# Three feed-forwards, each with its up and down projections as one run of weight units

## The chip, the core and the metric

The kernel runs on one core of one Trainium2 chip. The metric is the device time of one launch in microseconds (us), the median of several runs. The engines are named as in the profile: PE is TensorE's matmul, PEld its weight load, DVE is VectorE, ACT is ScalarE, POOL is GpSimd, and SP is SyncE, which here only issues DMAs.

## The reference, cut to what matters

The program computes three transformer-like blocks in sequence on one sequence of 512 tokens with 1,024 features, all in float32. The change touches the three feed-forwards and, beside the first two, one product of the second block:

```
# first block, twice (ffn1 and ffn2), FF1 = 2816
u  = silu(x @ w_gate) * (x @ w_up)          # 1024 -> 2816
x  = x + 0.5 * (u @ w_down)                 # 2816 -> 1024, then a layer norm follows
# second block, needed only later
mod = silu(c) @ w_ada + b_ada               # 1024 -> 6144, one row
# third block, FF3 = 4096
u  = square(relu(rms_norm(x) @ w_ff1))      # 1024 -> 4096
x  = x + u @ w_ff2                          # 4096 -> 1024, then the last norm
```

Half of `mod` (24 rows of `w_ada` of 1,024 numbers on 128 partitions) is worked out beside each of the first two feed-forwards' down projections.

## The kernel before

**Numbers in two parts.** A float32 product is made of three matmuls on rounded halves. `Parts` (line 76) holds a `hi` and a `lo` tile, and `products` (line 92) gives hi·hi, hi·lo and lo·hi. Activations lie with features on the partitions and 512 tokens along the free axis. One matmul takes a 128x128 block of weights and 512 columns. So a k-block of 128 input features costs three matmuls.

**linear (line 523)** makes one projection in one Block, the construct in which each engine gets its own instruction stream; a Block ends when all engines have arrived. Weights come in units of `kg` k-blocks: 8 for an input of 1,024 or 4,096 features, 11 for 2,816. A tile of 128 output features is one unit in the up projections, two units in the down projections of 2,816 features, and four in that of 4,096. SP fetches the units into `w_ring` of `slots` places; the fetch of unit u + slots waits for `w_ready`, so until unit u is split. DVE splits a unit (`split_block`, line 644): a cast (line 648) gives hi, a subtraction (line 650, recorded as L90, the helper's line) gives lo and raises `w_ready`. There are two `w_parts` places, so the split of unit u waits until PE is done with unit u - 2 (`units_done`, kept 2 ahead by line 608). PE (line 600) waits for `w_ready` and for a free PSUM bank. Then ACT or DVE take the bank away.

The order of work on DVE in `linear` is: split all units of the next tile, then take away this tile (`body`, line 652):

```python
            def body(i, final, first=False):
                for j in range(lot):
                    if first and j == 0 and m == 1:
                        pass
                    elif j + 1 < lot:
                        split_block(i, j + 1)
                    elif not final:
                        split_block(i + 1, 0)
```

`linear` is called with hardware loops (`Fori`) or, with `unrolled=True`, written out. The up projections and the third block's down projection run in hardware loops; the down projections of the first block are written out.

**ffn (line 1008)** allocates `hidden`, then calls `linear` for the down projection with `before=up`, so that the up projection's whole Block runs in between; the first four units of the down weights (704 KB each) are fetched at the start of the up Block (`also`, line 1014). `swiglu_up` (line 806) is the up projection with gate and up tiles in turn: ACT makes the silu of the gate tile (line 819), DVE multiplies (line 826), casts to `hidden_hi` (line 830) and subtracts to `hidden_lo` (line 832). The down projection's DVE work per tile is `residual_out` (line 792): x += 0.5·tile (line 796) and the running sum for the next norm (line 147).

**Modulation (line 932)** runs beside the down projection. `place` (line 942) fetches four rows of `w_ada` (512 KB each) into `ada_ring` right before the Block. After each tile DVE multiplies four rows into `ada_sums` (lines 975 and 978); SP refills the ring two rows at a time as they are used (line 958). PE adds the partitions up with 8 matmuls per group of 8 rows (line 988, 16 passes in the profile): group 0 after tile 3, group 1 after tile 5, group 2 after the last tile. Then DVE adds the bias (line 996, `end`).

**Third block.** `relu_square_up` (line 3182) makes the up projection with a ring of two places: DVE makes relu·rstd (line 3196), ACT squares (line 3191) and rounds (line 3193), DVE subtracts (line 3201). Then a `Tally` is made (line 135: POOL clears a tile) and a second `linear` (line 3178) with a ring of four places makes the down projection: its first fetch is issued after the up Block has ended.

Of the kernel before, what the change touches and what calls it, by code (L numbers as in the profile page):

```python
# [6 lines left out]
F32 = mybir.dt.float32  # L7
# [7 lines left out]
P = 128  # L15
# [108 lines left out]
class Tally:  # L124
# [5 lines left out]
    def __init__(self, p, squares, slot=0):  # L130
# [4 lines left out]
        p.nc.gpsimd.memset(self.total, 0.0).then_inc(self.added, 1)  # L135
# [642 lines left out]

def at_block(ap, n, halves=1):

    d = ap[:, bass.ds(n, 1), :].rearrange("p a t -> p (a t)")
    return d if halves == 1 else d.rearrange("p (a t) -> p a t", a=halves)
# [23 lines left out]
def swiglu_up(p, w, x, hidden, stages, also):  # L806

    nc = p.nc
    with ExitStack() as ctx:
        room = p.sb(ctx, "room", [P, 4, T])  # L810
        silu, product = room[:, 0:2, :], room[:, 2:4, :]
        silu_ready, multiplied, hi_written, lo_written = p.sems(
            ctx, "silu_ready", "multiplied", "hi_written", "lo_written")

        def act_out(act, i, j, n, psum, bank_free):
            if j % 2:
                return

            nc.scalar.activation(silu[:, j // 2, :], psum, ACT.Silu).then_inc(silu_ready, 1)

        def dve_out(dve, i, j, n, psum, bank_free):
            if j % 2 == 0:
                return
            pair, t = i * 2 + j // 2, j // 2
            dve.wait_ge(silu_ready, pair + 1)
            nc.vector.tensor_tensor(product[:, t, :], silu[:, t, :], psum, ALU.mult).then_inc(multiplied, 1)
            dve.wait_ge(multiplied, pair + 1)
            dve.sem_inc(bank_free[j - 1], 1)
            dve.sem_inc(bank_free[j], 1)
            nc.vector.tensor_copy(at_block(hidden.hi, pair), product[:, t, :]).then_inc(hi_written, 1)  # L830
            dve.wait_ge(hi_written, pair + 1)
            nc.vector.tensor_tensor(at_block(hidden.lo, pair), product[:, t, :],
                                    at_block(hidden.hi, pair).bitcast(F32), ALU.subtract).then_inc(lo_written, 1)

        linear(p, "up", w, DB, 2 * FF1 // P, x, act_out=act_out, dve_out=dve_out, stages=lambda c: stages(c, room[:]),
               also=also)
# [95 lines left out]
class Modulation:  # L932
# [9 lines left out]
    def place(self, ctx):  # L942
        p, nc = self.p, self.p.nc
# [3121 lines left out]
```

## Time and profile before

| | us |
|---|---|
| Time, median of 3 runs (lowest to highest) | 3932.45 (3930.39 to 3935.6) |
| Span of the profiled execution, first to last instruction | 3929.5 |
| First feed-forward: first up matmul, first down matmul, last down matmul starts | 18.65, 266.08, 391.06 |
| Second feed-forward, the same | 764.25, 1012.89, 1138.19 |
| Third feed-forward, the same | 3548.38, 3736.05, 3912.37 |

The profile gives no time of its own execution other than the span. The span lies 2.95 us under the median of the runs and 0.9 us under the lowest of them; what lies around the span is start and end of the launch. In the timeline a row has the start in us, the duration in us, the engine, the line, and in brackets the engine's idle time before the instruction and who ended it. Matmuls are pipelined: one is shown as 0.39 us long, but the next one starts 0.227 us after it.

### The profile page before, as it was taken

Reading aid. Unit: us, or ns where it says so; the run is one execution under the profiler, and the core shown is the slowest. Engines: PE = TensorE matmul, PEld = TensorE weight load, DVE = VectorE, ACT = ScalarE, POOL = GpSimd, SP = SyncE. Lnnn points to the kernel's source line nnn. Section 1 sums busy time; section 2 is a strip of 40 time slices with the busy share of each in tenths; the row PEclk is TensorE's granted clock in tenths of the full one; section 3 lists DMA queues with packets and bytes.
Section 4 is the critical chain, followed back from the end, with each engine's and each line's share of the span. In section 5 each row is a group of like instructions: output and inputs, shape, how many; then the busy total and the mean of one; then the engine's idle time right before and its main releaser. Section 6 shows DMA issues by size and latency. Waiting matters only on the chain. (4 is left out here: it accounts for less than half of the span.)

```text
span 3929.5 us, 49677 instructions
## 1 busy us (share of the span) xinstructions
PE 3642.0 (93%) x18733; PEld 3149.0 (80%) x18733; DVE 2580.7 (66%) x4179; ACT 1156.6 (29%) x1992; POOL 351.8 (9%) x285
## 2 busy tenths in 40 slices
PE   8999888899989997999999989999989989789998
PEld 7878665588756685899999989999968949677786
DVE  4556685655556666598999868888866546656544
ACT  2100223211014232133678843333332113402200
POOL 0000001000000020012213212323200000000000
PEclk9999999999999998999999999999989989899999
DMA  4324310233341102168889889999922211022232
GB/s 156 96 82 173 110 36 22 93 96 97 137 148 60 37 1 76 59 206 290 291 294 323 307 298 356 350 355 353 330 95 91 62 34 54 1 86 92 84 113 75
DMA packets 201103, 591.13 MB, mean 150 GB/s; under 512 B 23360, under 2 KB 81600, under 8 KB 198976
## 3 DMA queue, kind: packets, MB, share of 16 engines
q1 hardware_dynamic: 164048, 454.34, 34.7%
q0 software_dynamic: 36864, 134.23, 9.5%
q8 instruction: 121, 1.98, 0.2%
q14 instruction: 70, 0.57, 0.0%
HBM read 536.07 MB, written 52.43 MB: 150 GB/s over the span
## 5 line engine op out<-in xcount | busy, mean ns | idle before, releaser
L90 DVE TENSOR_TENSOR w_lo<-w_ring,w_hi 128x1024 fp32r<-128x1024 f32 (+1 forms) x336 | 424.5, 1263 | 11.5
L90 DVE TENSOR_TENSOR split_lo<-expert_tiles,split_hi 128x1024 fp32r<-128x1024 f32 x256 | 312.8, 1222 | 135.6 <-ACT split_hi L3057 92.8
L648 DVE CAST w_hi<-w_ring 128x1024 fp32r<-128x1024 f32 (+1 forms) x272 | 194.1, 714 | 304.2 <-PE banks L600 288.0
L600 PE MATMUL banks<-x_hi,w_hi 128*128 128x512 f32 x896 | 353.2, 394 | 25.9 <-DVE x_lo L90 24.7
L2729 PE MATMUL up_ps<-h_hi,split_hi 128*128 128x384 f32 x1024 | 351.3, 343 | 14.7 <-DVE split_lo L90 12.5
L3043 PE MATMUL out_ps<-w_hi,split_hi 128*128 128x384 f32 x1024 | 343.7, 336 | 9.8 <-DVE w_lo L90 9.7
L600 PE MATMUL banks<-x_lo,w_hi 128*128 128x512 f32 x896 | 351.4, 392 | 0.0
L600 PE MATMUL banks<-x_hi,w_lo 128*128 128x512 f32 x896 | 351.2, 392 | 0.0
L2729 PE MATMUL up_ps<-h_hi,split_lo 128*128 128x384 f32 x1024 | 344.6, 337 | 0.0
L2729 PE MATMUL up_ps<-h_lo,split_hi 128*128 128x384 f32 x1024 | 344.5, 336 | 0.0
L3043 PE MATMUL out_ps<-w_lo,split_hi 128*128 128x384 f32 x1024 | 343.2, 335 | 0.0
L3043 PE MATMUL out_ps<-w_hi,split_lo 128*128 128x384 f32 x1024 | 343.2, 335 | 0.0
L600 PE MATMUL banks<-hidden_hi,w_hi 128*128 128x512 f32 x608 | 240.1, 395 | 20.1 <-DVE w_lo L90 20.1
L600 PE MATMUL banks<-hidden_lo,w_hi 128*128 128x512 f32 x608 | 239.0, 393 | 0.0
L600 PE MATMUL banks<-hidden_hi,w_lo 128*128 128x512 f32 x608 | 238.7, 393 | 0.0
L3057 ACT ACTIVATE split_hi<-expert_tiles 128x1024 fp32r<-128x1024 f32 x128 | 135.7, 1060 | 330.5 <-PE out_ps L3043 324.4
L600 PEld LDWEIGHTS banks<-x_hi,w_hi 128*128 128x128 f32 x896 | 169.6, 189 | 68.8 <-issue 16.9
L2459 POOL DMA_INDIRECT gathered<-peer_u_rows,expert_ids x128 | 147.3, 1151 | 694.3 <-DVE gathered L2466 407.6
L2729 PEld LDWEIGHTS up_ps<-h_hi,split_hi 128*128 128x128 f32 x1024 | 194.4, 190 | 17.6 <-DVE split_lo L90 17.4
L3043 PEld LDWEIGHTS out_ps<-w_hi,split_hi 128*128 128x128 f32 x1024 | 193.2, 189 | 11.2 <-DVE split_lo L90 10.9
L600 PEld LDWEIGHTS banks<-x_hi,w_lo 128*128 128x128 f32 x896 | 169.8, 189 | 35.7
L600 PEld LDWEIGHTS banks<-x_lo,w_hi 128*128 128x128 f32 x896 | 169.8, 190 | 34.3
(638 smaller groups left out, 7731.7 us busy)
## 6 DMA issues: line engine op xcount, KB each, us to landing
expert_tiles<-peer_u SPq DMA_DIRECT2D x128, 512.0 KB, 5.1
expert_tiles<-peer_v SPq DMA_DIRECT2D x128, 512.0 KB, 5.6
w_ring<-w_in SPq DMA_DIRECT2D x104, 512.0 KB, 3.6
w_ring<-ffn_up SPq DMA_DIRECT2D x88, 512.0 KB, 3.6
w_ring<-w_ff SPq DMA_DIRECT2D x64, 512.0 KB, 3.8
ada_ring<-w_ada SPq DMA_DIRECT2D x48, 512.0 KB, 6.1
peer_acts<-act_ring SPq DMA_DIRECT2D x128, 192.0 KB, 5.5
peer_gates<-staging SPq DMA_DIRECT2D x12, 2048.0 KB, 10.9
```

Source lines behind the costliest of these rows:

```text
L90: return nc.vector.tensor_tensor(self.lo[at], value, self.hi[at].bitcast(F32), ALU.subtract)
L600: last = nc.tensor.matmul(banks[:, j, s, 0:n], a[:, u % 2, k, :], b[:, g * kg + k, x_from + c:x_from + c + n], start=(g == 0 and k == 0 an ...
L648: nc.vector.tensor_copy(w_parts.hi[:, u % 2], ring[:, u % slots]).then_inc(hi_ready, 1)
L2459: return self.p.nc.gpsimd.indirect_dma_start(self.ring[:, u, :], None, table, bass.IndirectOffsetOnAxis(ap=self.ids[:, j:j + 1], axis=0)) \
L2729: last = nc.tensor.matmul(up_ps[:, n % 3, 0:DENSE], a[:, n % 2, k, :], b[:, k, P:T], start=(k == 0 and part_ == 0), stop=(k == DB - 1 and ...
L3043: last = nc.tensor.matmul(out_ps[:, b, P:T], a[:, n % 2, b * P:b * P + P], r[:, n % 2, :], start=(n == 0 and part == 0), stop=(n == NKEYS ...
L3057: nc.scalar.activation(v.hi[:, n % 2, :], slot(n), ACT.Copy).then_inc(v_hi_ready, 1)
```

## The change

All three feed-forwards get a function `feed_forward` that makes up and down in one Block. The units of both are numbered through: first one unit per up tile, then the pieces of the 8 down tiles. A down piece has at most 8 k-blocks (`DOWN_PIECE`): 2,816 features are cut into pieces of 7, 7 and 8, and 4,096 features into four of 8. There is one `w_ring` (four places, two in the third block), one set of four PSUM banks, and everything is written out without hardware loops. PE waits for the up tiles it needs at the first down tile only (`hidden_written`). On DVE the split of one next unit goes ahead of each unit's take-away. The modulation's ring and sums lie where `x_parts` lay, so its first four rows are fetched only after the last up unit is done; later four rows are fetched together, once per tile; the rows of a tile are multiplied ahead of the tile's take-away; the sums by PE come after tiles 2, 4 and 6, and the bias is added ahead of the last tile's take-away. In the third block the squares go through `tally.total` in place of `hidden.lo`, and POOL clears the sums inside the Block.

```diff
+DOWN_PIECE = 8
+def feed_forward(p, w1, nb1, w2, kb2, x, hidden_written, hidden, act_up, dve_up, dve_down, stages, also=None, beside=None,
+                 slots=RING, pool_beside=None):
+    nc = p.nc
+    LOT = 4
+    cuts = -(-kb2 // DOWN_PIECE)
+    starts = [kb2 * i // cuts for i in range(cuts + 1)]
+    pieces = [(a, b - a) for a, b in zip(starts, starts[1:])]
+    ups, tiles = nb1, nb1 + DB
+    units = ups + DB * cuts
+    def tile_of(u):
+        return u if u < ups else ups + (u - ups) // cuts
+    def piece_of(u):
+        return (0, DB) if u < ups else pieces[(u - ups) % cuts]
+    def begins(u):
+        return u < ups or (u - ups) % cuts == 0
+    def ends(u):
+        return u < ups or (u - ups) % cuts == cuts - 1
+    with ExitStack() as ctx:
+        ring = p.sb(ctx, "w_ring", [P, slots, DOWN_PIECE, P])
+        landed = p.sems(ctx, *[f"w_landed{u}" for u in range(slots)])
+        bank_free = p.sems(ctx, *[f"bank_free{j}" for j in range(LOT)])
+        hi_ready, w_ready, units_done = p.sems(ctx, "hi_ready", "w_ready", "units_done")
+        def fetch(u):
+            at, size = piece_of(u)
+            source = w1[u] if u < ups else w2[tile_of(u) - ups, :, at:at + size, :]
+            nc.sync.dma_start(ring[:, u % slots, 0:size, :], source).then_inc(landed[u % slots], 16)
+        for u in range(slots):
+            fetch(u)
+            if also is not None and u in also:
+                also[u]()
+        front = stages(ctx)
+        w_parts = Parts(p, ctx, "w", [P, 2, DOWN_PIECE, P])
+        banks = p.ps(ctx, "banks", [P, LOT, 512])
+        if beside is not None:
+            beside.place_sums(ctx)
+        block = ctx.enter_context(nc.Block())
+        @block.sync
+        def _(sp):
+            for u in range(units):
+                if u + slots < units:
+                    sp.wait_ge(w_ready, u + 1)
+                    fetch(u + slots)
+                if beside is not None and u > ups:
+                    if u == ups + 1:
+                        sp.wait_ge(units_done, ups)
+                    beside.sync(sp, u - ups - 1, cuts)
+        if pool_beside is not None:
+            block.gpsimd(pool_beside)
+        @block.tensor
+        def _(pe):
+            for stage in front:
+                stage.tensor(pe)
+            for u in range(units):
+                n, (at, size) = tile_of(u), piece_of(u)
+                pe.wait_ge(w_ready, u + 1)
+                if begins(u) and n >= LOT:
+                    pe.wait_ge(bank_free[n % LOT], n // LOT)
+                if n == ups:
+                    pe.wait_ge(hidden_written, at + size)
+                moving = x if u < ups else hidden
+                for k in range(size):
+                    if u == 0:
+                        pe.wait_ge(front[-1].lo_ready, k + 1)
+                    for part, (a, b) in enumerate(w_parts.products(moving)):
+                        last = nc.tensor.matmul(banks[:, n % LOT, :], a[:, u % 2, k, :], b[:, at + k, :],
+                                                start=(begins(u) and k == 0 and part == 0),
+                                                stop=(ends(u) and k == size - 1 and part == 2))
+                last.then_inc(units_done, 1)
+                if beside is not None and n >= ups and ends(u):
+                    beside.tensor(pe, n - ups)
+        @block.scalar
+        def _(act):
+            for stage in front:
+                stage.scalar(act)
+            for n in range(ups):
+                act_up(act, n, banks[:, n % LOT, :], bank_free, units_done)
+        @block.vector
+        def _(dve):
+            def split(u):
+                size = piece_of(u)[1]
+                dve.wait_ge(landed[u % slots], 16 * (u // slots + 1))
+                if u >= 2:
+                    dve.wait_ge(units_done, u - 1)
+                nc.vector.tensor_copy(w_parts.hi[:, u % 2, 0:size], ring[:, u % slots, 0:size]).then_inc(hi_ready, 1)
+                dve.wait_ge(hi_ready, u + 1)
+                w_parts.rest(nc, (slice(None), u % 2, slice(0, size)), ring[:, u % slots, 0:size]).then_inc(w_ready, 1)
+            for stage in front[:-1]:
+                stage.vector(dve)
+            front[-1].vector(dve, lambda: split(0), lambda: split(1))
+            for u in range(units):
+                if 1 < u + 1 < units:
+                    split(u + 1)
+                n = tile_of(u)
+                if not ends(u):
+                    continue
+                if n < ups:
+                    dve_up(dve, n, banks[:, n % LOT, :], bank_free, units_done)
+                    continue
+                if beside is not None:
+                    beside.vector(dve, n - ups)
+                dve.wait_ge(units_done, u + 1)
+                dve_down(dve, None, n % LOT, n - ups, banks[:, n % LOT, :], bank_free)
...
+def swiglu(p, w1, w2, x, hidden, room, residual, stages, also, beside):
+    silu, product = room[:, 0:2, :], room[:, 2:4, :]
+    silu_ready, multiplied, hi_written, lo_written = p.sems(None, "silu_ready", "multiplied", "hi_written", "lo_written")
+    def act_up(act, n, psum, bank_free, units_done):
+        if n % 2:
+            return
+        act.wait_ge(units_done, n + 1)
+        nc.scalar.activation(silu[:, n // 2 % 2, :], psum, ACT.Silu).then_inc(silu_ready, 1)
+    def dve_up(dve, n, psum, bank_free, units_done):
+        if n % 2 == 0:
+            return
+        pair, t = n // 2, n // 2 % 2
+        dve.wait_ge(units_done, n + 1)
+        dve.wait_ge(silu_ready, pair + 1)
+        nc.vector.tensor_tensor(product[:, t, :], silu[:, t, :], psum, ALU.mult).then_inc(multiplied, 1)
+        dve.wait_ge(multiplied, pair + 1)
+        dve.sem_inc(bank_free[(n - 1) % 4], 1)
+        dve.sem_inc(bank_free[n % 4], 1)
+        nc.vector.tensor_copy(hidden.hi[:, pair, :], product[:, t, :]).then_inc(hi_written, 1)
+        dve.wait_ge(hi_written, pair + 1)
+        hidden.rest(nc, (slice(None), pair, slice(None)), product[:, t, :]).then_inc(lo_written, 1)
+    feed_forward(p, w1, 2 * FF1 // P, w2, FF1 // P, x, lo_written, hidden, act_up, dve_up, residual, stages, also, beside)
...
     def place(self, ctx):
-        p, nc = self.p, self.p.nc
+        p = self.p
         self.acc = p.sb(ctx, "ada_sums", [P, 3, D])
         self.ring = p.sb(ctx, "ada_ring", [P, ADA_RING, D])
-        self.sums = p.ps(ctx, "mod_sums", [P, 3 * DB])
         self.landed = p.sems(ctx, *[f"ada_landed{u}" for u in range(ADA_RING)])
         self.multiplied, self.summed, self.mod_ready = p.sems(ctx, "multiplied", "summed", "mod_ready")
-        for r in range(ADA_RING):
-            self.fetch(nc.sync, r)
-        return []
+    def place_sums(self, ctx):
+        self.sums = self.p.ps(ctx, "mod_sums", [P, 3 * DB])
     def fetch(self, queue, r):
         g, k = 3 * self.half + r // DB, r % DB
         queue.dma_start(self.ring[:, r % ADA_RING, :], self.p.dram["w_ada"][k, :, g * D:g * D + D]) \
             .then_inc(self.landed[r % ADA_RING], 16)
-    def sync(self, sp, i, u):
-        first = (4 * i + u) * 2
-        for r in range(first, first + 2):
+    def sync(self, sp, i, cuts):
+        if i == 0:
+            for r in range(ADA_RING):
+                self.fetch(sp, r)
+        done = min(ADA_ROWS, 4 * (i // cuts))
+        before = min(ADA_ROWS, 4 * ((i - 1) // cuts)) if i else 0
+        for r in range(before, done):
             if r + ADA_RING < ADA_ROWS:
                 sp.wait_ge(self.multiplied, r + 1)
                 self.fetch(sp, r + ADA_RING)
-    def vector(self, dve, i, j):
+    def vector(self, dve, n):
         nc = self.p.nc
-        first = (2 * i + j) * 4
-        for r in range(first, min(first + 4, ADA_ROWS)):
+        for r in range(4 * n, min(4 * n + 4, ADA_ROWS)):
             g, k = r // DB, r % DB
             dve.wait_ge(self.landed[r % ADA_RING], 16 * (r // ADA_RING + 1))
             row, at, c = self.ring[:, r % ADA_RING, :], self.acc[:, g, :], self.p.silu_c[:, k:k + 1]
...
                 dve.wait_ge(self.multiplied, r)
                 ins = nc.vector.scalar_tensor_tensor(out=at, in0=row, scalar=c, in1=at, op0=ALU.mult, op1=ALU.add)
             ins.then_inc(self.multiplied, 1)
-    def tensor(self, pe, i):
-        for g in range(i - 1, i):
-            if g < 0:
-                continue
-            pe.wait_ge(self.multiplied, DB * g + DB)
-            for k in range(DB):
-                last = self.p.nc.tensor.matmul(self.sums[:, g * DB + k:g * DB + k + 1], self.acc[:, g, k * P:k * P + P],
-                                               self.p.ones[:, 0:1], start=True, stop=True)
-            last.then_inc(self.summed, 1)
+        if n == DB - 1:
+            self.end(dve)
+    def tensor(self, pe, n):
+        if n not in (2, 4, 6):
+            return
+        g = n // 2 - 1
+        pe.wait_ge(self.multiplied, DB * g + DB)
+        for k in range(DB):
+            last = self.p.nc.tensor.matmul(self.sums[:, g * DB + k:g * DB + k + 1], self.acc[:, g, k * P:k * P + P],
+                                           self.p.ones[:, 0:1], start=True, stop=True)
+        last.then_inc(self.summed, 1)
...
+        def ffn(w1, w2, prepare, tally, beside, fetch_x=None):
+                with ExitStack() as c2:
+                    x_parts = Parts(p, c2, "x", [P, DB, T])
+                    end = p.at
+                beside.place(c)
+                p.sb(c, "fill", [P, (end - p.at) // 4])
+                room = p.sb(c, "room", [P, 4, T])
+                swiglu(p, w1, w2, x_parts, hidden, room, residual_out(p, x, 0.5 / ALPHA, tally),
+                       lambda c3: prepare(c3, x_parts, room[:]), {} if fetch_x is None else {0: fetch_x}, beside)
...
+def relu_square(p, w1, w2, x, hidden, tally, sums, residual, stages):
+    relu_done, squared, rounded, lo_written = p.sems(None, "relu_done", "squared", "rounded", "lo_written")
+    def act_up(act, n, psum, bank_free, units_done):
+        act.wait_ge(relu_done, n + 1)
+        nc.scalar.activation(tally.total, tally.total, ACT.Square).then_inc(squared, 1)
+        act.wait_ge(squared, n + 1)
+        nc.scalar.activation(hidden.hi[:, n, :], tally.total, ACT.Copy).then_inc(rounded, 1)
+    def dve_up(dve, n, psum, bank_free, units_done):
+        dve.wait_ge(units_done, n + 1)
+        nc.vector.scalar_tensor_tensor(out=tally.total, in0=psum, scalar=0.0, in1=tally.scratch,
+                                       op0=ALU.max, op1=ALU.mult).then_inc(relu_done, 1)
+        dve.wait_ge(relu_done, n + 1)
+        dve.sem_inc(bank_free[n % 4], 1)
+        dve.wait_ge(rounded, n + 1)
+        hidden.rest(nc, (slice(None), n, slice(None)), tally.total).then_inc(lo_written, 1)
+    def clear_sums(pool):
+        pool.wait_ge(rounded, FF3 // P)
+        pool.wait_ge(lo_written, FF3 // P)
+        sums.clear()
+    feed_forward(p, w1, FF3 // P, w2, FF3 // P, x, lo_written, hidden, act_up, dve_up, residual, stages,
+                 slots=2, pool_beside=clear_sums)
```

Of the lines left out, those of `Tally` split its clearing off into `clear`, and `third_block` calls `relu_square` in place of `relu_square_up` and the second `linear`.

## Rows read from the trace of the kernel before

**Rows 1.** Part 1 of the page: busy time and share of the span.

```profile
PE 3642.0 (93%) x18733; PEld 3149.0 (80%) x18733; DVE 2580.7 (66%) x4179; ACT 1156.6 (29%) x1992; POOL 351.8 (9%) x285
```

**Rows 2.** Windows: length, busy (instructions) of PE, PEld, DVE, ACT, POOL, PEclk, DMA, GB/s.

```profile
30.00:260.00 230.00, 230.00 (x1017) 190.45 (x1016) 114.81 (x145) 25.41 (x31) 0.00 (x0) 1.00 0.29 87
270.00:391.00 121.00, 121.00 (x551) 100.72 (x550) 72.67 (x66) 0.00 (x0) 0.00 (x0) 1.00 0.45 160
```

**Rows 3.** Timeline of PE at the three seams between up and down.

```profile
266.08 0.79 PE L600 MATMUL banks<-hidden_hi,w_hi 128*128 128x512 f32 x1 [5.31 <-DVE w_lo L90]
...
269.93 0.39 PE L600 MATMUL banks<-hidden_hi,w_hi 128*128 128x512 f32 x1
...
1012.89 0.79 PE L600 MATMUL banks<-hidden_hi,w_hi 128*128 128x512 f32 x1 [5.31 <-DVE w_lo L90]
...
1017.28 0.39 PE L600 MATMUL banks<-hidden_lo,w_hi 128*128 128x512 f32 x1
...
3726.17 0.39 PE L600 MATMUL banks<-h_hi,w_lo 128*128 128x512 f32 x1
3736.05 0.79 PE L600 MATMUL banks<-hidden_hi,w_hi 128*128 128x512 f32 x1 [9.49 <-DVE w_lo L90]
...
3741.22 0.40 PE L600 MATMUL banks<-hidden_hi,w_hi 128*128 128x512 f32 x1
```

**Rows 4.** Windows of 1 us behind the first seam, columns as in rows 2.

```profile
266.00:267.00 1.00, 0.92 (x2) 0.82 (x3) 0.97 (x3) 0.00 (x0) 0.00 (x0) 0.50 1.04 397
...
270.00:271.00 1.00, 1.00 (x6) 0.83 (x5) 0.00 (x0) 0.00 (x0) 0.00 (x0) 1.00 1.04 427
```

**Rows 5.** Timeline of DVE at the second and the third seam.

```profile
1007.67 0.69 DVE L826 TENSOR_TENSOR room<-room,banks 128x512 f32<-128x512 f32 x1 [6.99 <-PE banks L600]
...
1010.28 0.89 DVE L648 CAST w_hi<-w_ring 128x1408 fp32r<-128x1408 f32 x1 [0.53 <-PEq L608]
1011.21 1.62 DVE L90 TENSOR_TENSOR w_lo<-w_ring,w_hi 128x1408 fp32r<-128x1408 f32 x1
...
3728.87 0.69 DVE L3201 TENSOR_TENSOR hidden_lo<-hidden_lo,hidden_hi 128x512 fp32r<-128x512 f32 x1 [1.58 <-ACT hidden_hi L3193]
3733.96 0.69 DVE L648 CAST w_hi<-w_ring 128x1024 fp32r<-128x1024 f32 x1 [4.40 <-DMA w_ring<-w_ff]
```

**Rows 6.** Timeline of PE and DVE at the end of the first down projection.

```profile
391.29 1.84 PE L988 MATMUL mod_sums<-consts,ada_sums 128*128 128x1 f32 x16
...
392.21 0.69 DVE L147 TENSOR_TENSOR tally<-tally,x 128x512 f32<-128x512 f32 x1
393.17 0.18 DVE L996 TENSOR_TENSOR mod<-mod_sums,cols 128x24 f32<-128x24 f32 x1 [0.26 <-PE mod_sums L988]
```

**Rows 7.** Timeline of DVE, first down projection and, last two, the stage behind it.

```profile
300.57 0.68 DVE L796 SCALAR_TENSOR_TENSOR x<-banks,x 128x512 f32<-128x512 f32 x1
301.29 0.69 DVE L147 TENSOR_TENSOR tally<-tally,x 128x512 f32<-128x512 f32 x1
301.90 5.44 DVE L978 SCALAR_TENSOR_TENSOR ada_sums<-ada_ring,silu_c,ada_sums 128x1024 f32<-128x1024 f32 x4
...
316.86 0.75 DVE L975 TENSOR_SCALAR ada_sums<-ada_ring,silu_c 128x1024 f32<-128x1024 f32 x1
...
402.59 0.69 DVE L648 CAST w_hi<-w_ring 128x1024 fp32r<-128x1024 f32 x1
403.31 1.23 DVE L90 TENSOR_TENSOR w_lo<-w_ring,w_hi 128x1024 fp32r<-128x1024 f32 x1
```

**Rows 8.** DMA issues, count, KB, median us to landing: first burst; tile `ada_ring`: all 48.

```profile
ada_ring<-w_ada SPq DMA_DIRECT2D x4, 512.0 KB, 6.5
...
DMA to landing us min/median/max: 3.5/6.1/8.8
```

**Rows 9.** Timeline of SP: the issue of that first burst.

```profile
263.21 1.91 SPq L955 DMA_DIRECT2D ada_ring<-w_ada  x4
```

**Rows 10.** Part 6 of the page: DMA issues, count, KB each, median us to landing.

```profile
peer_gates<-staging SPq DMA_DIRECT2D x12, 2048.0 KB, 10.9
```

More of the change, by code:

```diff
@@ L124, with __init__ @@
 class Tally:
-    def __init__(self, p, squares, slot=0):
+    def __init__(self, p, squares, slot=0, later=False):
         self.p, self.squares, self.total, self.scratch = p, squares, p.tally[:, slot, :], p.tally[:, 1 - slot, :]
@@ L134, in __init__, with clear @@
             (self.squared,) = p.sems(None, "squared")
-        p.nc.gpsimd.memset(self.total, 0.0).then_inc(self.added, 1)
+        if not later:
+            self.clear()
+    def clear(self):
+        self.p.nc.gpsimd.memset(self.total, 0.0).then_inc(self.added, 1)
     def take(self, dve, x, n):
@@ L803, in residual_out @@
     return out
-def swiglu_up(p, w, x, hidden, stages, also):
+def swiglu(p, w1, w2, x, hidden, room, residual, stages, also, beside):
     nc = p.nc
[L809 to L836, printed above, removed]
@@ L1044, in first_block @@
         sum1 = Tally(p, False)
-        ffn(d["ffn1_up"], d["ffn1_down"], split_inputs, sum1, fetch_x, Modulation(p, c_cols, mod, 0))
+        ffn(d["ffn1_up"], d["ffn1_down"], split_inputs, sum1, Modulation(p, c_cols, mod, 0), fetch_x)
         p.clear_semaphores()
@@ L1082, in first_block @@
         ffn(d["ffn2_up"], d["ffn2_down"], lambda c, x_parts, room: layer_norm(
-            c, ln2_g, ln2_b, x_parts, sum2, squares=room), sum3, beside=Modulation(p, c_cols, mod, 1))
+            c, ln2_g, ln2_b, x_parts, sum2, squares=room), sum3, Modulation(p, c_cols, mod, 1))
         return sum3
@@ L3172, in third_block @@
             hidden = Parts(p, c, "hidden", [P, FF3 // P, T])
-            with ExitStack() as c2:
-                h_parts = Parts(p, c2, "h", [P, DB, T])
-                relu_square_up(p, d["w_ff1"], h_parts, hidden, squares, lambda c3: [
-                    RootSplit(p, c3, x, h_parts, DB, norm2, squares, squares.scratch)])
-            squares = Tally(p, True)
-            linear(p, "ff2", d["w_ff2"], FF3 // P, DB, hidden, dve_out=residual_out(p, x, 1.0, squares))
-        finish(p, x, final, squares, out)
@@ new lines, in third_block @@
+            h_parts = Parts(p, c, "h", [P, DB, T])
+            sums = Tally(p, True, later=True)
+            relu_square(p, d["w_ff1"], d["w_ff2"], h_parts, hidden, squares, sums, residual_out(p, x, 1.0, sums), lambda c3: [
+                RootSplit(p, c3, x, h_parts, DB, norm2, squares, squares.scratch)])
+        finish(p, x, final, sums, out)
+def relu_square(p, w1, w2, x, hidden, tally, sums, residual, stages):
+    nc = p.nc
+    relu_done, squared, rounded, lo_written = p.sems(None, "relu_done", "squared", "rounded", "lo_written")
[18 more added lines that the diff above has]
+                 slots=2, pool_beside=clear_sums)
```

35 lines of the change are left out of this document (removed).

## The prediction

> **What bounds the kernel now.** I read the page first, then windows of the stages, then PE's and DVE's timelines at the places the change touches, and the DMA views last. PE is busy 93% of the span [rows 1]. Within the touched stages it is busier still: in the first feed-forward PE is busy for all of 230 us of the up projection and all of 121 us of the down projection, at a granted clock of 1.00 (2.4 GHz), with DVE half to 60% busy [rows 2]. 1,017 matmuls in 230 us are 0.226 us each; single spacings read 0.22 or 0.23, and I use 0.227. So inside these stretches only fewer matmuls could help, and their number stays. What can be won lies between them: at each seam from up to down PE stands still, 5.31, 5.31 and 9.49 us, and the first matmuls after it come slowly [rows 3], at a granted clock of 0.50 (1.2 GHz) that rises to 1.00 some four us later [rows 4].
>
> **The seams go.** A wait is counted from the modelled end of the last matmul, 0.39 us after its start, while the next could start 0.227 us after it. So the gaps are 0.16 us longer than shown: 5.47 + 5.47 + 9.65 = 20.6 us. After them the timeline lists 9, 10 and 12 matmuls before the first quick one, which take 3.85, 4.39 and 5.17 us [rows 3] where 0.227 us each would make 2.04, 2.27 and 2.72: 1.8 + 2.1 + 2.45 = 6.4 us. Together 27.0 us. PE had stood still in front of each of these ramps; without the gap I expect no fall of the clock there.
>
> A sentence beside it: the Trainium skill (TensorE: Matmul & The Clock Gate, Part 1) says that the number of slow matmuls at a start differs from run to run, 6, 11 or 14 in one kernel. The rows' 9, 10 and 12 agree; by the page the three ramps would be worth 3.6 to 8.4 us (an estimate) in another run, and the gain summed below 20 to 25 us in place of 23.
>
> What must hold for the gap to vanish: DVE's last take-away and the split of the second down piece must fit beside the first piece's matmuls. A consumer starts 0.09 us after the last matmul's modelled end (1012.89 - 5.31 = 1007.58, DVE at 1007.67), which is 0.25 us after PE's next slot. Product, cast and subtraction take until 1010.28 - 0.53 = 1009.75, so 2.08 us [rows 5]. A split of 8 k-blocks is a cast of 0.69 us and a subtraction of 1.23 us; one of 11 takes 0.89 and 1.62; a line through both gives 0.62 and 1.10 for 7. The subtraction starts 0.03 us after the cast's end; a following instruction overlaps the one before by 0.08 us (301.29 + 0.69 against 301.90) [rows 5, 7]. So a split of 7 occupies 1.67 us and is ready after 1.75 us, and PE starts 0.06 us later (1012.83 to 1012.89). The second piece is ready at 0.25 + 2.08 + 1.75 + 0.06 = 4.1 us; the first, 21 matmuls, lasts 4.77 us. In the third block the last subtraction ends at 3729.56, 3.16 us after the next slot (3726.40) [rows 3, 5]; a split of 8 makes it 5.1 us, against 24 matmuls in 5.45 us. All three fit; the third has only 0.3 us to spare. The third piece waits for all of `hidden`, done at about 2.3 us and needed at 9.5 us.
>
> **The modulation sums.** Groups 0 and 1 move from behind one tile to behind another, PE pays them both times. Group 2 stood behind the last tile: 1.84 us on PE, beside which DVE worked anyway; only 393.35 - 392.90 = 0.45 us of it (the bias add behind the running sum) was on the path [rows 6]. Now its 1.84 us stand in PE's full stream. That is a loss of 1.4 us, twice: +2.8 us.
>
> **DVE at the tile boundary.** Count from the slot of a tile's first matmul; the tile before ended with a piece of 24 matmuls. The split of this tile's first piece could start at -5.45 + 0.25 = -5.20 and occupies DVE until -3.53. Four modulation rows take 5.44 us less the overlap, 5.36; the first row of a group takes 0.75 instead of 1.28, so every other tile has 4.83 [rows 7]. They end at 1.83 (or 1.30). Residual and running sum, 0.72 + 0.61, end at 3.16; the next piece's split is ready at 4.91, and PE starts at 4.97 (or 4.44) where it could at 4.77. So PE waits 0.2 us behind tiles 1, 3 and 5, with 0.3 us to spare behind 0, 2 and 4: 0.6 us a feed-forward, +1.2 us. Bounds: nothing, if the waits overlap more, to 3 us. In the third block squares replace the rows: three instructions, about 2.1 us, and a split of 1.95 end at 4.3, under 5.45: nothing.
>
> Here a rule speaks against the change. The rows show instructions that follow within 0.03 us or overlap. The Trainium skill (VectorE: DVE Perf Modes, The DRAIN you can't avoid) says that after each operation the next one waits about its duration less 266 ns; a 0.69 us cast would be followed by 0.42 us of nothing. With the row's 0.03 us the boundary costs 1.2 us in all; by the page it is the fourth rival below.
>
> **SP's queue and the ring of modulation rows.** Before, four rows were fetched ahead of the Block and two at a time later; now four follow each other once per tile, queued on SP behind the fetch that waits for the tile's second split (4.9). At 0.48 us each (1.91 for four) they are issued at 5.4, 5.9, 6.4 and 6.8, behind a weight piece. A tile is 66 matmuls, 14.98 us, so the next tile's rows start at 14.98 - 3.53 = 11.45, 1.34 us apart: each may take 6.0, 6.9, 7.7 and 8.7 us to land. The first burst of four had a median of 6.5 us, all 48 3.5 to 8.8, median 6.1 [rows 8, 9]; in such a burst 397 to 427 GB/s moved [rows 4]. They come in time, hardly early. I take 0; up to 0.6 us late per tile would be 4 us more in both feed-forwards. Who waits for a late row: DVE, behind it the residual and the next split, behind that PE. At tile 0 SP waits for the last up unit before the first four; behind that wait stands only the fetch of a piece needed two units later. They are issued from 4.4 on and needed at 11.45: nothing.
>
> **At nothing.** Loops written out: the up projection in loops and the down projection written out both run without a gap [rows 2], so neither gain nor loss shows. The third block's ring of two places: a piece is fetched one unit (5.45 us) ahead, and a 512 KB row lands in 3.5 us when it has the engines to itself [rows 8]; if it took over 9 us, PE would wait there. The four down pieces no longer fetched at the start: nobody waited for them. POOL's clearing in the Block is first needed 20 us later.
>
> **Sum.** -27.0 + 2.8 + 1.2 = -23.0 us. Against the profiled execution: a span of 3929.5 becomes 3906.5. The median of the runs is 2.95 us above that span, and I carry this over: 3909.5 us.
>
> **Rivals.**
> - *Rows late, part of the gain lost.* If the first row of each burst took the 8.8 us seen at worst, it would be 2.75 us late. Tiles 1, 3 and 5 would lose that, tile 0 2.4 us, tiles 2 and 4, after which the sums give 1.84 us, 0.6 us each: 11.8 us a feed-forward, 23.7 in all, time 3933, no change. For it: the fetch stands behind a split. Against it: 8.8 was the slowest of 48. Chance 0.07.
> - *Rows late, slower than before.* The rows share the DMA engines and could land only all together; a transfer of 2,048 KB, as much as four rows, took 10.9 us [rows 10]. Then the first is 4.85 us late: 14.6 + 4.5 + 5.4 = 24.4 us a feed-forward, 49 in all, time 3958. It turns slower by over 0.2% from a landing of 9.4 us on. Against it: the first burst's median of 6.5, and a first landing after 3.5 [rows 8]. Chance 0.05.
> - *The seam half stays.* If DVE is 2 us later at each seam than worked out, PE stops for 1 to 2 us and the clock may fall again: 12 us stay, time 3921. For it: 0.3 us of slack in the third block. Chance 0.08. That the seam stays whole isn't to be expected, as no barrier is left in it.
> - *DVE pauses after each operation.* Splits, rows and residual would end at 11.2 instead of 4.97: 6.4 us for six tiles less 3.7, twice: 69 us, time 3978. The row of 0.03 us [rows 7] speaks against it. Chance 0.01.
>
> **How the numbers follow.** The forecast, 13 to 27 us gained, has 0.79. A measurement of this kernel can tell about 0.2%, 8 us, from no change. Faster by more: the forecast and the half seam, 0.87. Same: 0.07. Slower: 0.06. The forecast's own range: ramps 1 us either way (9 to 12 matmuls), runs 2.6 us either way (3930.39 to 3935.6), boundary and ring up to 6 us more, so 3905 to 3919. The half seam takes it to 3921.
>
> **What would show it.** Right: PE without a gap at the three seams and PEclk 1.00 there; 1.84 us of `mod_sums` ahead of the last tile; PE waits of some 0.2 us for w_lo behind tiles 1, 3 and 5; no DVE wait on `ada_ring`. Wrong: DVE idle on DMA `ada_ring`, PE waiting for w_lo for over 1 us per tile, or a gap of over 1 us at a seam.

## The result and the profile after

The changed kernel takes **3900.62 us** (median of 4 runs, 3899.97 to 3901.57), the kernel before 3931.42 in runs beside it: ratio 0.9925 [0.9913, 0.9936]. With the runs of the experiments below, 11 of the changed kernel have a median of 3901.29 and 52 of the kernel before one of 3928.85: 27.6 us less. The forecast was 3909.5, and the time lies 4.4 us under the low end of its range.

Part 1 of the page of the changed kernel answers to [rows 1]: as many matmuls, and 9 us less of PE busy time. Of these, 4.8 us lie in the three feed-forwards, where no matmul runs slowly behind a seam any more; the rest lies in stages that the change does not touch.

```profile
PE 3632.8 (93%) x18733; PEld 3142.6 (81%) x18733; DVE 2585.4 (66%) x4211; ACT 1131.6 (29%) x1972; POOL 346.9 (9%) x285
```

PE's timeline at the three seams, in place of [rows 3]:

```profile
260.73 0.39 PE L866 MATMUL banks<-x_hi,w_lo 128*128 128x512 f32 x1
260.95 0.39 PE L866 MATMUL banks<-hidden_hi,w_hi 128*128 128x512 f32 x1
...
1001.03 0.39 PE L866 MATMUL banks<-x_hi,w_lo 128*128 128x512 f32 x1
1001.26 0.39 PE L866 MATMUL banks<-hidden_hi,w_hi 128*128 128x512 f32 x1
...
3709.56 0.39 PE L866 MATMUL banks<-h_hi,w_lo 128*128 128x512 f32 x1
3709.79 0.39 PE L866 MATMUL banks<-hidden_hi,w_hi 128*128 128x512 f32 x1
```

Each first down matmul starts 0.22 or 0.23 us after the last up matmul; there were 5.31, 5.31 and 9.49 us of idle time. The window that answers to the first of [rows 4] shows PE full at a granted clock of 1.00 where it was 0.50 (columns as in rows 2):

```profile
261.00:262.00 1.00, 1.00 (x6) 0.84 (x5) 0.69 (x1) 0.00 (x0) 0.00 (x0) 1.00 0.00 0
```

What is left in the way is in the view of the waits of the first down projection (engine, line, what for: us in all, times, longest), and at such a place in the timelines of PE and DVE:

```profile
PEld banks L866 <- DVE w_lo L90: 1.5, 3, 0.5
```

```profile
295.40 0.39 PE L866 MATMUL banks<-hidden_hi,w_lo 128*128 128x512 f32 x1
295.86 0.50 PE L866 MATMUL banks<-hidden_hi,w_hi 128*128 128x512 f32 x1
296.20 0.40 PE L866 MATMUL banks<-hidden_lo,w_hi 128*128 128x512 f32 x1
...
287.37 5.45 DVE L1112 SCALAR_TENSOR_TENSOR ada_sums<-ada_ring,silu_c,ada_sums 128x1024 f32<-128x1024 f32 x4
292.73 0.68 DVE L926 SCALAR_TENSOR_TENSOR x<-banks,x 128x512 f32<-128x512 f32 x1
293.45 0.69 DVE L151 TENSOR_TENSOR tally<-tally,x 128x512 f32<-128x512 f32 x1
294.06 0.62 DVE L887 CAST w_hi<-w_ring 128x896 fp32r<-128x896 f32 x1
294.71 1.09 DVE L90 TENSOR_TENSOR w_lo<-w_ring,w_hi 128x896 fp32r<-128x896 f32 x1
```

DVE has rows, residual, running sum and split one behind the other without a pause, and the split comes a little late. PE's starts are 0.46 and then 0.34 us apart, where 0.227 is the full pace: 0.23 us of waiting and 0.11 us more at the restart. A restart of about the same size, 0.10 us, stands behind the modulation sums, which moved in front of the last tile in place of [rows 6]:

```profile
370.46 1.84 PE L1124 MATMUL mod_sums<-consts,ada_sums 128*128 128x1 f32 x16
```

The next matmul starts 1.70 us after it and the one behind that 0.33 later, so a group costs 1.70 + 0.33 - 0.23 = 1.80 us of PE's stream. The rows of `w_ada` (all 48, issue to landing) come about as in [rows 8], where the median was 6.1 us and the longest 8.8, and DVE never waited for one:

```profile
DMA to landing us min/median/max: 4.5/5.9/8.5
```

### The profile page after: what moved, and what is told of

Its sections match the earlier page's. It is cut to its first block and busy times, and to the rows that moved or that the text cites. A ratio compares the mean times of both kernels' runs of the same rounds, so it can differ in the third digit from the quotient of the medians.

```text
span 3899.8 us, 48424 instructions
## 1 busy us (share of the span) xinstructions
PE 3632.8 (93%) x18733; PEld 3142.6 (81%) x18733; DVE 2585.4 (66%) x4211; ACT 1131.6 (29%) x1972; POOL 346.9 (9%) x285
## 5 line engine op out<-in xcount | busy, mean ns | idle before, releaser
L90 DVE TENSOR_TENSOR w_lo<-w_ring,w_hi 128x1024 fp32r<-128x1024 f32 (+1 forms) x352 | 427.1, 1213 | 12.1
L866 PE MATMUL banks<-x_hi,w_hi 128*128 128x512 f32 x704 | 276.5, 393 | 16.2 <-DVE x_lo L90 16.2
L866 PE MATMUL banks<-x_lo,w_hi 128*128 128x512 f32 x704 | 275.7, 392 | 0.0
L866 PE MATMUL banks<-x_hi,w_lo 128*128 128x512 f32 x704 | 275.5, 391 | 0.0
L887 DVE CAST w_hi<-w_ring 128x1024 fp32r<-128x1024 f32 (+1 forms) x200 | 135.9, 679 | 201.5 <-PE banks L866 197.1
L3182 ACT ACTIVATE split_hi<-expert_tiles 128x1024 fp32r<-128x1024 f32 x128 | 135.7, 1061 | 339.2 <-PE out_ps L3168 331.6
L2874 ACT ACTIVATE split_hi<-expert_tiles 128x1024 fp32r<-128x1024 f32 x127 | 134.1, 1056 | 207.4 <-PE up_ps L2854 205.8
L2854 PEld LDWEIGHTS up_ps<-h_lo,split_hi 128*128 128x128 f32 x1024 | 193.9, 189 | 0.0
L2854 PEld LDWEIGHTS up_ps<-h_hi,split_lo 128*128 128x128 f32 x1024 | 193.7, 189 | 0.0
```

The source lines that it names most:

```text
L90: return nc.vector.tensor_tensor(self.lo[at], value, self.hi[at].bitcast(F32), ALU.subtract)
L866: last = nc.tensor.matmul(banks[:, n % LOT, :], a[:, u % 2, k, :], b[:, at + k, :], start=(begins(u) and k == 0 and part == 0), stop=(ends ...
L887: nc.vector.tensor_copy(w_parts.hi[:, u % 2, 0:size], ring[:, u % slots, 0:size]).then_inc(hi_ready, 1)
L2854: last = nc.tensor.matmul(up_ps[:, n % 3, 0:DENSE], a[:, n % 2, k, :], b[:, k, P:T], start=(k == 0 and part_ == 0), stop=(k == DB - 1 and ...
L2874: nc.scalar.activation(w.hi[:, n % 2], ring[:, n % RING3], ACT.Copy).then_inc(hi_ready, 1)
L3182: nc.scalar.activation(v.hi[:, n % 2, :], slot(n), ACT.Copy).then_inc(v_hi_ready, 1)
```

## Where the time went, stage by stage

Medians differ by 27.6 us where the sum said 23.0, so I cut PE's timeline of every profiled execution at the same matmuls. A stretch f1, f2 or f3 runs from a feed-forward's first up matmul to the first matmul of sums behind it; the change touches these three alone. "to f2" lies between f1 and f2, A, B and C between f2 and f3 (cut at the first matmul into `up_ps` and the first one from `kv` into `side`), and the tail from f3 to the end of the span. Before f1 come 18.2 to 18.9 us in every one.

```
kernel        span    f1     f2     f3    to f2     A       B      C     tail
before       3929.5 376.16 378.74 366.88 369.44 529.50 1200.83 675.06 14.19
same_before  3927.8 376.60 378.72 366.91 370.71 529.55 1196.16 676.41 14.20
before_b     3925.5 375.59 378.71 366.88 369.18 529.54 1196.76 675.73 14.19
before_c     3928.9 375.72 378.70 367.03 369.28 529.54 1199.20 676.52 14.20
after        3899.8 371.53 372.87 354.40 367.91 528.46 1197.89 674.80 13.24
same_after   3899.5 371.48 372.87 354.42 367.90 528.45 1196.91 675.73 13.25
after_b      3899.0 371.16 372.86 354.39 370.80 528.55 1194.85 674.75 13.25
after_c      3900.6 370.48 372.84 354.39 370.02 528.58 1197.26 675.36 13.25
seams_back   3922.3 376.83 379.82 360.93 368.40 531.77 1196.47 676.25 13.26
sums_last    3896.6 368.22 370.85 354.43 368.46 530.54 1196.33 676.22 13.24
best         3895.6 369.09 370.51 354.40 366.86 530.90 1196.51 675.85 13.25
ff3_only     3911.9 375.72 378.75 354.39 369.27 529.53 1196.18 676.31 13.24
ffn12_only   3913.6 370.32 372.86 366.97 369.85 528.57 1197.39 675.15 14.21
rows_late    3907.4 374.31 376.46 354.40 369.75 528.37 1196.69 675.93 13.24
```

Means of the four executions before and the four after: f1 -4.86, f2 -5.86, f3 -12.53, together **-23.25 us**. A is shorter by 1.03 and the tail by 0.95 on average, and both are shorter in each execution after than in any before. The other stages cannot be told apart one by one: "to f2", B and C scatter by 1.0 to 4.7 us between executions of one kernel, and their means are 0.5, 1.5 and 0.8 shorter after. Together, with what lies before f1, they took 2260.6 to 2264.0 us before and 2258.7 to 2261.0 after, 3.0 less on average; four executions do not settle whether any of that belongs to the change.

## Experiments

**The same kernels again.** No edit.

> The kernel before, unchanged, once more. In the first profile the three feed-forward stretches (first up matmul to the next stage's first sums) took 376.2, 378.7 and 366.9 us, the rest of the span 2807.7 us; with the change 371.5, 372.9, 354.4 and 2801.0. So 23.0 us came from the stretches and 6.7 us from stages that the change does not touch. Theory A (chance: TensorE's clock and the DMA-bound stage fall differently in each execution): the stretches come again within 1 us, the rest lies anywhere between about 2800 and 2811, and not always at 2807.7. Theory B (the untouched stages are really slower in the kernel before): the rest comes again at 2807.7 within 1 us. Time: 3925 to 3936 either way.

> The changed kernel, unchanged, once more. Theory A: stretches again 371.5, 372.9, 354.4 within 1 us, rest anywhere between 2797 and 2808, and over five rounds the mean gain tends to 23 us, ratio near 0.994. Theory B: rest again 2801.0 within 1 us, gain 30 us, ratio 0.9925.

> The kernel before, another execution, read by stages. If its first profile's 1200.8 us of the peer stage was chance: 1196 to 1198 here, and the stages outside the three stretches sum to 2805 to 2806. If the stages really are longer in the old form: 1200 again and 2807 or more. The tail 14.2 and the first part behind the second feed-forward 529.5 in either case.

> A third execution of the kernel before, the same expectations as for the second: peer stage 1196 to 1198 if chance, 1200 if the form, tail 14.2, all other stages within 1.5 us.

> The changed kernel, another execution. The three stretches 1098.8; the tail 13.25 and the first part behind the second feed-forward 528.4, which is 1.0 and 1.1 under the kernel before, if these two belong to the form. The peer stage 1196 to 1198 if it does not differ, 1193 or less if the changed kernel shortens it.

> A third execution of the changed kernel: stretches 1098.8, tail 13.25, 528.4 behind the second feed-forward; the other stages together 1 to 3 us under those of the kernel before if the saving outside the stretches is real beyond the tail, and equal if it was chance.

Measured: the kernel before against itself 1.0001 [0.9992, 1.001]; the changed kernel 3903.27 us, 0.9935 [0.9922, 0.9949]; the single runs 3927.67 and 3931.05 before, 3900.75 and 3902.34 after. B was 1196.16, 1196.76 and 1199.20 in the repeats of the kernel before: the 1200.83 of its first profile is the long end of a scatter and no property of the old form. The times exceed the spans by 2.15 us in each of the three repeats before, and by 1.79 or 1.80 in the four executions after.

**The seams back, in the new Block.** DVE splits the first down piece only after the last hidden tile is written:

```diff
-                if 1 < u + 1 < units:
+                if 1 < u + 1 < units and u + 1 != ups:
                     split(u + 1)
...
+                if u + 1 == ups:
+                    dve.wait_ge(hidden_written, kb2 - 1)
                 if n < ups:
                     dve_up(dve, n, banks[:, n % LOT, :], bank_free, units_done)
+                    if u + 1 == ups:
+                        split(ups)
```

> The changed kernel with the seams put back in part: the first down piece is split only after DVE's last take-away of the up projection. Theory of the seam: PE stands still for 0.25 + 2.1 + 1.75 + 0.06 = 4.1 us at the first two seams and 5.2 us at the third, and the 9 to 12 matmuls after each run at half clock, 1.8 to 2.5 us more: 13.4 + 6.4 = 19.8 us over the changed kernel, time 3920. Rival (the clock does not fall after a gap as short as 4 us, so the ramp was worth nothing by itself): 13.4 us, time 3914.

Measured: 3920.44 us, ratio 0.9979 [0.997, 0.9988], 19.2 us over the changed kernel. PE's timeline at the first and the second seam:

```profile
264.45 0.50 PE L866 MATMUL banks<-hidden_hi,w_hi 128*128 128x512 f32 x1 [3.90 <-DVE w_lo L90]
264.79 0.40 PE L866 MATMUL banks<-hidden_lo,w_hi 128*128 128x512 f32 x1
...
266.41 0.63 PE L866 MATMUL banks<-hidden_lo,w_hi 128*128 128x512 f32 x1
266.84 0.63 PE L866 MATMUL banks<-hidden_hi,w_lo 128*128 128x512 f32 x1
...
1011.00 0.79 PE L866 MATMUL banks<-hidden_hi,w_hi 128*128 128x512 f32 x1 [3.90 <-DVE w_lo L90]
1011.60 0.63 PE L866 MATMUL banks<-hidden_lo,w_hi 128*128 128x512 f32 x1
```

The gaps are 3.90, 3.90 and 4.77 us here. At the second and third seam the first matmul after the gap is slow at once. At the first seam the clock falls only behind the gap, after some matmuls at full pace, as windows of 1 us show:

```profile
265.00:266.00 1.00, 1.00 (x6) 0.77 (x5) 1.00 (x1) 0.00 (x0) 0.00 (x0) 0.95 0.43 75
266.00:267.00 1.00, 1.00 (x4) 0.81 (x3) 0.06 (x1) 0.00 (x0) 0.00 (x0) 0.50 0.89 340
```

The third stretch shows the gap and the slow start apart. Its up part, which ends in the gap, is 182.58 us against 177.66 after: 4.92, the 4.77 shown and the 0.16 that the modelled end hides. Its down part, with the slow start, is 178.35 against 176.74: 1.6. In all three stretches the order costs 1117.58 - 1098.42 = 19.2 us, as much as the medians differ. So the seams' gain is the gap and the slow matmuls behind it, and in the new Block DVE's order alone makes both. The gaps of the kernel before were 1.41, 1.41 and 4.72 us longer than these. There DVE split 11 k-blocks instead of 7 at the first two seams and waited 4.40 us for a DMA at the third [rows 5]; no run takes these parts, or the end of the Block, by themselves.

**The modulation sums behind the last tile again.**

```diff
-        if n not in (2, 4, 6):
+        if n not in (3, 5, 7):
             return
-        g = n // 2 - 1
+        g = (n - 3) // 2
```

and `beside.end` after DVE's last tile.

> The changed kernel with PE's modulation sums after tiles 3, 5 and 7 and the bias add at the very end, as before the change. My term: the sums of group 2 cost 1.84 us in PE's stream where only 0.45 us was on the path, so this wins 1.4 us per feed-forward, 2.8 us in all, time 3898. Rival (the sums ahead of the last tile hide a wait of PE that comes back): 0 to 1 us.

Measured: the down parts are 2.02 and 2.00 us shorter, 127.23 and 127.72. Part of that are waits: with the sums behind tiles 3 and 5, PE no longer waits there, and the view of the waits has one wait left of three:

```profile
PEld banks L866 <- DVE w_lo L90: 0.5, 1, 0.5
```

Two waits of 0.34 us make 0.68, so moving the sums itself was worth 2.02 - 0.68 = 1.34 a feed-forward, where the forecast had 1.4. The time, 3899.93 us, ratio 0.9933 [0.9919, 0.9946], lies 1.4 us under the changed kernel's 3901.29 and 3.3 us under the 3903.27 of the same rounds; with an interval of 5 us either way it cannot settle a term of 2.8. In the profile, stage A behind the second feed-forward became 2.0 us longer, and the clock goes with that. Windows (columns as in rows 2) 5 and 25 us behind the first matmul of sums (1130.98 in the changed kernel, 1125.86 here), the changed kernel first:

```profile
1136.00:1140.00 4.00, 4.00 (x9) 1.71 (x8) 1.94 (x4) 2.40 (x5) 0.00 (x0) 0.83 0.94 335
...
1156.00:1160.00 4.00, 4.00 (x9) 1.76 (x8) 0.42 (x1) 2.19 (x4) 0.00 (x0) 0.77 0.76 253
```

```profile
1131.00:1135.00 4.00, 4.00 (x7) 1.61 (x6) 1.82 (x4) 1.61 (x4) 0.00 (x0) 0.59 1.02 398
...
1151.00:1155.00 4.00, 4.00 (x7) 1.60 (x6) 1.29 (x2) 1.65 (x3) 0.00 (x0) 0.53 0.78 200
```

The same matmuls at the same distance from the first sums, and the clock is at 1.00 for less of it: 7 matmuls instead of 9 in four microseconds, twice. Over the whole of A the granted clock was at 0.50 for 81.9 us in each of the four executions before and for 74.7 to 78.2 us in the four after; it was 86.9 in sums_last, 87.3 in best and 91.6 in seams_back. In the same order A took 529.5, 528.4 to 528.6, 530.5, 530.9 and 531.8 us: from kernel to kernel, A is longer where more of it runs at the low clock. What moves the clock there is not shown.

**One feed-forward form at a time.** In ff3_only the kernel before gets the new third block (`relu_square`, `feed_forward`, the late clearing of the sums) and nothing else; ffn12_only is the changed kernel with the old third block:

```diff
-            relu_square(p, d["w_ff1"], d["w_ff2"], h_parts, hidden, squares, sums, residual_out(p, x, 1.0, sums), lambda c3: [
...
+                relu_square_up(p, d["w_ff1"], h_parts, hidden, squares, lambda c3: [
+                    RootSplit(p, c3, x, h_parts, DB, norm2, squares, squares.scratch)])
+            squares = Tally(p, True)
+            linear(p, "ff2", d["w_ff2"], FF3 // P, DB, hidden, dve_out=residual_out(p, x, 1.0, squares))
```

> Before, with the third feed-forward alone in the new form. If the saving lies in the three stretches alone and the rest of the difference in the medians is chance: the third stretch 366.9 to 354.4 us, so -12.5 us against before, ratio .9968, about 3916 at a median of before of 3928.5; the first two stretches stay at 376 and 379. The rival is that the new form also shortens what stands behind it: then the tail falls from 14.2 to 13.3 us and the time by over 13, ratio below .9962.

> The changed kernel with the third feed-forward as before. Stretches 1 and 2 at 371.5 and 372.9, the third at 366.9: -10.5 us against before, ratio .9973, about 3918, if all lies in the stretches. The rival, that the stages between them gain as well: -13 to -17 us, ratio .9957 to .9967, and the stretch of stages from the second feed-forward to the third below 2400 us.

Measured: 3915.11 us, 0.9966 [0.9954, 0.9979], and 3914.27 us, 0.9966 [0.9955, 0.9977]. Against 3928.85 they gain 13.7 and 14.6, together 28.3 where both in one kernel gain 27.6. For the third block the ratio does not separate the two theories, but the stages do, and the first, that all lies in the stretch, fell: 12.53 us are in f3, the tail is 13.24, and the time stands 1.77 us above the span instead of 2.15, so 12.53 + 0.95 + 0.38 = 13.9. The tail's 0.95 us is nearly all one pair of matmuls, the last norm's sums, which took 1.10 us instead of 2.04. PE's timeline of the kernel before and of ff3_only:

```profile
3915.26 2.04 PE L285 MATMUL sums<-tally,consts 128*128 128x512 f32 x2 [2.50 <-PEq L540]
```

```profile
3898.67 1.10 PE L289 MATMUL sums<-tally,consts 128*128 128x512 f32 x2 [2.50 <-PEq L814]
```

Both start the same 2.5 us after PE stopped. Windows of 1 us there, before and ff3_only:

```profile
3915.00:3916.00 1.00, 0.74 (x1) 0.50 (x2) 0.06 (x1) 0.20 (x1) 0.00 (x0) 0.57 0.00 0
```

```profile
3899.00:3900.00 1.00, 0.77 (x2) 0.00 (x0) 0.00 (x0) 0.20 (x1) 0.00 (x0) 1.00 0.00 0
3900.00:3901.00 1.00, 0.00 (x0) 0.00 (x0) 0.47 (x1) 0.49 (x1) 0.00 (x0) 0.88 0.00 0
```

With a clock of 0.57 in the first window, 0.14 of it was at 1.00: the fall is at 3915.14, 2.4 us after the end of the last down matmul (3912.76), just ahead of the sums. In ff3_only it is at 3900.76, 4.6 us after that end (3896.17), when the sums are done. All nine profiles with the new third block have a tail of 13.2 to 13.3, all five with the old one one of 14.2. Why the fall comes later in the new form is open. The missing stop at the seam is not the reason: seams_back stops there for 4.77 us and has 13.26.

For the first two feed-forwards, 14.6 us stand against -5.7 - 5.9 in the stretches, -1.0 in A and -0.4 around the span: 13.0. The rival's time came true, but its condition did not, as A, B and C sum to 2401.1 us. The last 1.6 us have no place: its runs reach from 3910.52 to 3926.53, and the intervals of both ratios are 0.1% either way, 4 us.

**Sums last, and the second piece split ahead of the residual.** As sums_last, and behind a tile's rows DVE splits the next piece before it takes the finished tile away:

```diff
-                if 1 < u + 1 < units:
+                early = beside is not None and u > ups and ends(u - 1)
+                if 1 < u + 1 < units and not early:
                     split(u + 1)
...
                     beside.vector(dve, n - ups)
+                    if u + 2 < units:
+                        split(u + 2)
```

> The modulation sums behind tiles 3, 5 and 7, and the split of the second piece of a tile ahead of the residual addition in all three runs. Sums alone gave 3.3 us of the first and 2.0 of the second stretch. The split ahead takes off at most 0.34 us behind each of tiles 1, 3 and 5 that the sums do not already cover: tile 1 alone, 0.34 twice, 0.7 us. Against the changed kernel -4.0 - 0.7 = -4.7 us, ratio to before .9923; nothing beyond the sums' part if DVE's residual comes late for the bank instead.

Measured: 3897.41 us, ratio 0.9924 [0.9911, 0.9937]; the stretches sum to 1094.00, 4.4 us under the changed kernel. The down parts are 126.86 and 127.37, 0.37 and 0.35 us under sums_last: the wait behind tile 1, 0.34 as read. No wait of PE for w_lo is left in the first down projection; A again gives back 2.4 us. The median is 3.9 us under the changed kernel's 3901.29, though the two intervals still overlap. It has the lowest median of the versions tried.

**The rows one unit later on SP.**

```diff
-                if beside is not None and u > ups:
-                    if u == ups + 1:
+                if beside is not None and u > ups + 1:
+                    if u == ups + 2:
                         sp.wait_ge(units_done, ups)
-                    beside.sync(sp, u - ups - 1, cuts)
+                    beside.sync(sp, u - ups - 2, cuts)
```

> The changed kernel with SP handing out the next ada rows one weight unit later: issued at about 283.4 us instead of 280.71 in the first feed-forward. They land 4.8 to 6.6 us after the issue, so at 288.2 to 290.0, where DVE takes the first at 287.37: 0.8 us late or more. If the allowance of the rows is what decides: a wait of 0.8 to 1.5 us on DVE behind each tile from the second on that PE sees, five tiles twice, +4 to +15 us. The rival is that DVE's idle time before the next piece takes it up: within 2 us of the changed kernel.

Measured: 3910.03 us, 0.9955 [0.9942, 0.9968], 8.7 us over the changed kernel; the down parts are 3.8 and 3.6 us longer. The view of tile `ada_ring` (idle time of DVE until such a DMA, times) and one wait on DVE's timeline:

```profile
  DMA ada_ring<-w_ada: 13.7, 20
```

```profile
287.47 5.45 DVE L1112 SCALAR_TENSOR_TENSOR ada_sums<-ada_ring,silu_c,ada_sums 128x1024 f32<-128x1024 f32 x4 [0.70 <-DMA ada_ring<-w_ada]
```

Of the 13.7 us that DVE waits in both feed-forwards, 7.4 reach PE. In the first they stand behind tiles 0, 1, 3 and 5, in one case with 1.77 us between two starts. The chain of the two rivals with late rows is real; counted from the first down matmul, the second burst is issued 22.5 us behind it (282.05 - 259.51) instead of 19.8 (280.71 - 260.95), and those 2.8 us are more than the change has to spare.

## Why the forecast was off, point by point

- **Seams: right.** Gaps gone, clock at 1.00. Counted back from the stretches with the losses of the next points, the seams gave 7.1, 7.5 and 12.5 us, against 7.3, 7.6 and 12.1 forecast. In the third, the up projection itself ran 0.4 us shorter (177.79 us from the start of its first matmul to that of its last, 177.43 after). One sum in the working is off: at the third seam 3.16 + 1.95 + 0.06 make 5.2 us and not 5.1, and the 0.3 us to spare go with the 5.2.
- **Ramps, the slow starts behind the gaps: right as a mean.** In the four executions before, counted as in the forecast, 9, 15, 8 and 8 matmuls were slow at the first seam, 10 each time at the second, 12, 11, 12 and 12 at the third. The Trainium skill (TensorE: Matmul & The Clock Gate, Part 1) says of a kernel's start that this number differs from run to run; the trace agrees at the first seam (1.6 to 3.0 us lost) and not at the second (2.1 or 2.2 each time).
- **Sums: the term was too large.** Moving them back won 1.34 us a feed-forward, where 1.4 was forecast. Against the kernel before the loss is less: a group costs 1.80 us, but the way from the last down matmul to the first matmul of the next stage fell from 3.75 to 3.16 us and from 4.80 to 3.64, so 1.2 us stay in the first and 0.6 in the second: 1.8 in all for the forecast 2.8.
- **Tile boundary: the term was too small.** The place was right, tiles 1, 3 and 5, and so was the wait, 0.23 us for 0.20. The 0.11 us of the slower restart was not counted: 0.34 three times, 1.0 us a feed-forward instead of 0.6, so 2.0 in all for 1.2. This miss of 0.8 and the 1.0 of the sums nearly cancel, which is luck: that the whole sum came so near owes something to it.
- **Rows: right,** at nothing; rows_late shows how near the other case is.
- **DVE without pauses: right.** A subtraction begins 0.03 us after a cast of 0.62 (294.06 + 0.62 to 294.71). The Trainium skill (VectorE: DVE Perf Modes, The DRAIN you can't avoid) would have 0.62 - 0.27 = 0.35 us of nothing there, an estimate, unless the second operation is one of those that the same section lets start earlier; the row decides.
- **The step that failed is the last, from the sum to the time:** a span of 3929.5 less 23.0, and 2.95 us carried over on top, with every untouched stage put at nothing. The sum, -23.0, stands against -23.25 in the stretches. But the span came out at 3899.8 instead of 3906.5, and the time of that execution lay 1.80 us above it instead of 2.95. Three things were taken as fixed. The base: the median of 3 runs, 3932.45, lay 3.6 us above that of 52, 3928.85. The stages behind the change: A and the tail gave 2.0 us more, with less of both at the low clock. What lies outside the span: 0.4 us. With 0.25 in the stretches, 0.7 by which the first median after lies under that of 11 runs, and 1.9 that remain, this makes the 8.9 us. The 1.9 have no cause shown; the means of "to f2", B and C point that way, within their scatter.
- **The range** allowed 2.6 us for the runs and nothing for the stages behind. The base alone was off by 3.6, those stages and the time around the span by 2.4.

## What to carry to other kernels

A stop of PE between two projections is worth its gap plus the slow matmuls behind it, and both go together once the next weights are split ahead of the last take-away. When work moves in front of a stream that is full, count the restart of PE too: here 0.11 us beside every wait. And a change in one stage can shift when the granted clock falls in the next ones, so a sum over the touched stages needs a margin for those behind, and a base from more than three runs.

## What the runs showed of the hardware

In front of the last norm the granted clock fell 2.3 to 2.4 us after the last matmul's end in the five profiles with the old form of the third block and 4.2 to 4.8 in the nine with the new one, though PE stands still for 2.5 us in both: the moment goes with the program, and not with the length of the stop alone. A pair of 128x512 matmuls of sums behind such a stop takes 1.10 us or 2.04 by it. One program's longest stage, B, took 1196.16 to 1200.83 us in four executions with nothing changed.
